# Unrolled prompt attention with overlapping rounds in a hybrid decoder step on one core

## The chip, the core and the metric

One Trainium2 chip, one of its cores. The metric is the device time of one execution in microseconds (us). Engines: TensorE (PE, with its weight loads PEld), VectorE (DVE), ScalarE (ACT), GpSimd (POOL), SyncE (SP). They run unsynchronized; each takes its own instructions in order, and semaphores hold an instruction until others have counted up. TensorE writes its results into eight PSUM banks, `pb[0]` to `pb[7]`, from which ACT and DVE read.

## The reference

One layer of a decoder for a prompt of 512 rows and 8 sample rows. An input projection makes, among others, queries, six key/value sets and gates; the prompt part of the sparse attention is what matters here (shortened):

```python
h = x @ w_in + b_in                      # queries, 3 x (keys, values), gates, merge gates
kc, vc = compress(kv[:, :, 0], ...), compress(kv[:, :, 1], ...)      # blocks of 32 positions
p_cmp = masked_softmax(q . kc)           # block branch: 16 blocks in a prompt of 512
o_cmp = p_cmp @ vc
o_sel = masked_softmax(q . k_sel) @ v_sel   # chosen blocks; in a prompt of 8 blocks all of them
o_win = masked_softmax(q . k_win) @ v_win   # sliding window of 512 positions
o = g[0] * o_cmp + g[1] * o_sel + g[2] * o_win
...
y = layer_norm(ALPHA * x + (sig(g_A) * a + sig(g_B) * b) @ w_out)
```

There are 8 heads in 2 key/value groups, and 2048 columns of each merge gate, g_A and g_B.

## The kernel before

All 520 rows (512 of the prompt, 8 of the samples) stand transposed in SBUF as a high and a low part, `xh` and `xl`. A projection of 128 columns is a unit: 16 pieces of weights, three matmuls each (`xh` by `wh`, `xl` by `wh`, `xh` by `wl`), for two halves of 260 rows, so 96 matmuls. The weights of a unit come by DMA into `wst[b]` (two buffers, b = 0 or 1), ACT copies them to `wh` (`split_hi`), DVE writes the rest to `wl` (`split_lo`), PE uses them, and ACT puts the result from two banks into `sig[b]`, from where POOL stores merge gates to HBM.

The prompt attention follows a phase of compression in which thirteen "late" units are done in pieces of an eighth, 12 matmuls (`late_fill`). Its head, L1003 to L1018: 20 eighths, 16 small transposes (the new sample rows, L1007, and the gate columns `gT`, L1011), the last 4 eighths, then waits for the copies of these.

The attention itself, L1022 to L1091, has four rounds of two heads, a round has eight steps, one for a head and a block of 128 query rows. In each step:

- PE `scores`: L1034 and L1036, scores for the chosen and the window branch, into banks 0 and 1;
- DVE `maxima` (L1954 to L1960): mask, row maxima, negated;
- ACT `exps` (L1530): exponentials to `prob`, with row sums;
- DVE `weigh` (L1990 to L1996): times the branch gate over the sum;
- PE `turn` (L1048): transposes into banks 5 and 6; ACT copies bank 5 (L1555), DVE bank 6 (`out_turned`, L2003) to `pT`;
- PE `values` (L1064, and L1057 for the block branch at the first step of a head) into bank 7; ACT takes a whole head out (L1536).

Between these, PE does one half (260 rows) of a unit of the merge gates in each step, in two parts of 24 matmuls, so that sixteen of the 32 merge gates are made inside the attention: `half_unit`, L838 to L840. ACT takes the halves out at L1565 and L1569 and splits the weights of the next unit in even steps; DVE's `split_lo` (L810) ends an even step.

A round begins with the block branch: PE block scores (L1026, 8 matmuls), DVE adds the mask, takes maxima and subtracts (L1966 to L1971, up to the semaphore `cx_ready`), ACT exponentials (L1522, `ce_ready`), DVE sums, reciprocals and gates (L1974 to L1983, `cp_ready`), PE transposes of the block probabilities (L1081, `ct_ready`) and ACT's copies of these to `pTc` (L1543, `ct_evac`), which the first `turn` waits for as it uses the same banks. On PE the scores of step 0 and one part of its gates stand between block scores and block transposes. The order is written out by hand on each engine. PE and DVE run a loop of two rounds for each key/value group, ACT a loop of three rounds and a last one.

ACT's queue ahead of round 1 is: `end_late(NCOMP)`, the scaling of the first two queries (`qs`), `end_late(NCOMP + 1)` (the gate columns `gT`), a copy of new rows, `end_late(NCOMP + 2)` (L1344 into `sig`: it waits for the last late eighth on PE), a wait for six small stores, and then `attention_round`.

Of the kernel before, what the change touches and what calls it, by code (L numbers as in the profile page):

```python
# [26 lines left out]
ALU = mybir.AluOpType  # L27
# [37 lines left out]
def build(nc, x_prompt, x_sample, cache_cmp_k, cache_cmp_v, cache_slc_k, cache_slc_v, cache_win_k,  # L65
# [5 lines left out]
    with ExitStack() as ctx:  # L71
# [252 lines left out]
        N = (8, 9)  # L324
# [22 lines left out]
        def late_tile(k):  # L347

            return T_GA + 4 + k if k < NCOMP else {NCOMP: T_GA + 14, NCOMP + 1: 36, NCOMP + 2: T_GA + 15}[k]
# [9 lines left out]
        def pair_tiles(p):  # L359

            first = 24 + 2 * p if p < 6 else 16 + 2 * (p - 6)
            return first, first + 1

        def kept_at(p):

            return {2: 0, 4: 2}.get(p) if p < 6 else 2 * p - 8
# [59 lines left out]
        def _(sp):  # L426
# [53 lines left out]
            def pair_col(p, n):  # L480

                return C_KV + (2 * p + n) * P if p < 6 else C_Q + (2 * (p - 6) + n) * P
# [16 lines left out]
            load_unit(1, 2, gate_unit(4))  # L499
            for q in (0, 1):  # L500
                quarter_free(q, LASTP)
            load_unit(0, 2, gate_unit(5))
# [57 lines left out]
            for b in range(2):  # L560
                load_unit(b, N[b], gate_unit(16 + b))
# [7 lines left out]
            with sp.Fori(1, 8) as i:  # L569
                for b in range(2):  # L570
                    load_unit(b, i + N[b], gate_unit(i * 2 + (16 + b)))
# [66 lines left out]
        def _(pool):  # L638
# [23 lines left out]
            def spill_gates(fills):  # L662

                with pool.Fori(0, 8) as i:
                    for b in range(2):
                        pool.wait_ge(evac[b], i + (fills[b] + 2))
                        pool.dma_start(gates_dram[bass.ds(i * 2 + (16 + b), 1)].rearrange("o p c -> p (o c)"),
# [11 lines left out]
            for p in range(NPAIR):  # L679
                if kept_at(p) is not None:  # L680
                    pool.wait_ge(c_done, 3 * p + 3)
                    pool.wait_ge(part_out, 5 * p + 5)
                    pool.dma_start(kept[kept_at(p):kept_at(p) + 2].rearrange("a p c -> p a c"), pair_out(p)[:, :, :]
# [14 lines left out]
            spill_gates(N)  # L698
            for b in range(2):
                pool.wait_ge(spill[b], 16 * (spills(b, N[b]) + 8))  # L700
# [127 lines left out]
        def half_unit(pe, b, n, h, part, unit_before):  # L828

            if part == 0:  # L830
                if h == 0:
                    pe.wait_ge(w_lo[b], n + 1)
                    pe.wait_ge(gh_evac, unit_before)
                else:
                    pe.wait_ge(evac[1 - b], n + (N[1 - b] - N[b] + 1 + b))
            for k in range(part * KD // 2, (part + 1) * KD // 2):
# [4 lines left out]
            if part == 1:  # L841
# [9 lines left out]
        def _(pe):  # L851
# [151 lines left out]
            late_fill(20)  # L1003
# [5 lines left out]
            pe.wait_ge(evac[0], N[0] + 1)  # L1009
# [8 lines left out]
            pe.sem_inc(pt_done, 2)  # L1018
            pe.sem_inc(pv_done, 1)
            for kvh in range(NKV):  # L1020
                with pe.Fori(0, 2) as r:
                    rnd = r + 2 * kvh  # L1022
                    pe.wait_ge(q_ready, rnd + 1)
                    for hp in range(2):
                        for rt in range(RT):
                            last = pe.matmul(pb[4][:, (hp * 4 + rt) * PBLK:(hp * 4 + rt + 1) * PBLK],  # L1026
                                             qs[:, hp, rt * P:(rt + 1) * P], pkc[:, kvh, :], start=True, stop=True)
                    last.then_inc(cs_ready, 1)

                    def scores(s):  # L1030
                        hp, rt = s // 4, s % 4
                        n = (rt + 1) * P
                        pe.wait_ge(e_done, rnd * 8 + s + 1)
                        pe.matmul(pb[0][:, 0:n], qs[:, hp, rt * P:n], kvT[:, SLC_K + kvh, 0:n],  # L1034
                                  start=True, stop=True)
                        pe.matmul(pb[1][:, 0:n], qs[:, hp, rt * P:n], kvT[:, WIN_K + kvh, 0:n],  # L1036
# [1406 lines left out]
```

## Time and profile before

| | |
|---|---|
| median of 3 runs | 1631.98 us (1631.88 to 1632.55) |
| profiled execution, its own time | 1631.56 us |
| its span | 1630.1 us |
| PE busy | 1592.5 us (98%) |
| PEld busy | 1549.4 us (95%) |
| DVE busy | 880.1 us (54%) |
| ACT busy | 556.3 us (34%) |
| granted TensorE clock, mean | 0.993 of full speed |
| its digits in the 40 slices | 9 in all but the last, which has 8 |
| attention, four rounds | 554.66 to 851.8 us |

The table is of one profiled execution. The matmuls overlap in the pipeline, each record is longer than the distance to the next, so what PE loses is read from starts, or from the idle time that the list of waits puts before an instruction. Lines with L are those of the kernel before.

### The profile page before, as it was taken

Reading aid. Unit: us, or ns where it says so; the run is one execution under the profiler, and the core shown is the slowest. Engines: PE = TensorE matmul, PEld = TensorE weight load, DVE = VectorE, ACT = ScalarE, POOL = GpSimd, SP = SyncE. Lnnn points to the kernel's source line nnn. Section 1 sums busy time; section 2 is a strip of 40 time slices with the busy share of each in tenths; the row PEclk is TensorE's granted clock in tenths of the full one; section 3 lists DMA queues with packets and bytes.
Section 4 is the critical chain, followed back from the end, with each engine's and each line's share of the span. In section 5 each row is a group of like instructions: output and inputs, shape, how many; then the busy total and the mean of one; then the engine's idle time right before and its main releaser. Section 6 shows DMA issues by size and latency. Waiting matters only on the chain.

```text
span 1630.1 us, 33973 instructions
## 1 busy us (share of the span) xinstructions
PE 1592.5 (98%) x12915; PEld 1549.4 (95%) x12915; DVE 880.1 (54%) x1550; ACT 556.3 (34%) x841; POOL 174.0 (11%) x331
## 2 busy tenths in 40 slices
PE   8999999999999999999999999999999999999995
PEld 7999999999999998999999999899999999999995
DVE  5977675554543444444435556654544444555675
ACT  4544443211111333333332333532323333333331
POOL 0000000000000000000001551462000000000000
PEclk9999999999999999999999999999999999999998
DMA  8466658868758232222218465666234444577683
GB/s 232 147 194 185 188 161 203 254 196 211 229 182 241 74 91 68 68 66 81 75 46 258 108 170 138 172 162 176 66 102 128 139 137 139 158 220 220 196 245 102
DMA packets 366979, 253.74 MB, mean 156 GB/s; under 512 B 19645, under 2 KB 353091, under 8 KB 366066
## 3 DMA queue, kind: packets, MB, share of 16 engines
q1 hardware_dynamic: 318802, 186.58, 41.3%
q0 software_dynamic: 16320, 43.11, 8.4%
q10 hardware_dynamic: 31744, 22.56, 5.0%
q8 instruction: 69, 1.13, 0.3%
q14 instruction: 44, 0.36, 0.1%
HBM read 230.73 MB, written 30.27 MB: 160 GB/s over the span
## 4 chain that ended last, share of the span: by engine, by line
PE 91%; DVE 3%; SPq 2%; DMA 1%; issue 1%; DVEq 1%; ACT 1%; ACTq 0%
PE bank L822 12%; PE bank L823 12%; PE bank L824 12%; PE bank L981 5%; PE bank L929 4%; PE bank L930 4%; PE bank L928 4%; PE bank L1277 4%; PE bank L1278 4%; PE bank L1279 4%; PE bank L838 4%; PE bank L839 4%; PE bank L840 4%; PE bank L1064 2%; PE bank L1136 1%; PE bank L1153 1%
## 5 line engine op out<-in xcount | busy, mean ns | idle before, releaser
L822 PE MATMUL bank<-xh,wh 128*128 128x260 f32 x1280 | 370.0, 289 | 0.5 <-issue 0.3
L823 PE MATMUL bank<-xl,wh 128*128 128x260 f32 x1280 | 363.4, 284 | 0.0
L824 PE MATMUL bank<-xh,wl 128*128 128x260 f32 x1280 | 363.3, 284 | 0.0
L810 DVE TENSOR_TENSOR wl<-wst,wh 128x2048 fp32r<-128x2048 f32 (+1 forms) x119 | 238.5, 2004 | 183.4 <-ACT wh L805 183.1
L805 ACT ACTIVATE wh<-wst 128x2048 fp32r<-128x2048 f32 (+1 forms) x119 | 200.5, 1685 | 183.6 <-PE bank L824 135.1
L822 PEld LDWEIGHTS bank<-xh,wh 128*128 128x128 f32 x1280 | 243.2, 190 | 3.2 <-issue 2.0
L823 PEld LDWEIGHTS bank<-xl,wh 128*128 128x128 f32 x1280 | 243.2, 190 | 0.0
L824 PEld LDWEIGHTS bank<-xh,wl 128*128 128x128 f32 x1280 | 243.1, 190 | 0.0
L838 PE MATMUL bank<-xh,wh 128*128 128x260 f32 x512 | 154.5, 302 | 0.0
L1277 PE MATMUL bank<-xh,wh 128*128 128x264 f32 (+1 forms) x512 | 147.3, 288 | 0.0
L839 PE MATMUL bank<-xl,wh 128*128 128x260 f32 x512 | 144.5, 282 | 0.0
L840 PE MATMUL bank<-xh,wl 128*128 128x260 f32 x512 | 144.5, 282 | 0.0
L823 PE MATMUL bank<-yl,wh 128*128 128x260 f32 x512 | 144.4, 282 | 0.0
L1279 PE MATMUL bank<-xh,wl 128*128 128x264 f32 (+1 forms) x512 | 144.4, 282 | 0.0
L824 PE MATMUL bank<-yh,wl 128*128 128x260 f32 x512 | 144.3, 282 | 0.0
L822 PE MATMUL bank<-yh,wh 128*128 128x260 f32 x512 | 144.3, 282 | 0.0
L1278 PE MATMUL bank<-xl,wh 128*128 128x264 f32 (+1 forms) x512 | 144.3, 282 | 0.0
L981 PE MATMUL bank<-xt,w 128*128 128x128 f32 (+1 forms) x896 | 102.3, 275 | 0.0
L981 PEld LDWEIGHTS bank<-xt,w 128*128 128x128 f32 x896 | 101.3, 192 | 0.0
L839 PEld LDWEIGHTS bank<-xl,wh 128*128 128x128 f32 x512 | 96.5, 189 | 3.1 <-issue 1.9
L838 PEld LDWEIGHTS bank<-xh,wh 128*128 128x128 f32 x512 | 96.5, 188 | 3.1 <-issue 1.9
L1277 PEld LDWEIGHTS bank<-xh,wh 128*128 128x128 f32 x512 | 96.5, 188 | 0.4
(359 smaller groups left out, 3225.8 us busy)
## 6 DMA issues: line engine op xcount, KB each, us to landing
wst<-in_w_in SPq DMA_DIRECT2D x56, 1024.0 KB, 6.1
wst<-in_w_out SPq DMA_DIRECT2D x32, 1024.0 KB, 5.9
wst<-in_w_in SPq DMA_DIRECT2D x40, 512.0 KB, 4.0
merge_gates<-sig POOLq DMA_DIRECT2D x32, 260.0 KB, 2.3
sig<-merge_gates POOLq DMA_DIRECT2D x32, 260.0 KB, 2.9
stage<-in_cache_cmp_k SPq DMA_DIRECT2D x64, 128.0 KB, 3.1
stage<-in_cache_cmp_k ACTq DMA_DIRECT2D x64, 128.0 KB, 3.3
stage<-in_cache_cmp_v SPq DMA_DIRECT2D x64, 128.0 KB, 3.3
```

The costliest lines, as they stand in the source:

```text
L805: act.activation(wh[:, b, 0:k], wst[:, b, 0:k], ACT.Copy).then_inc(w_hi[b], 1)
L810: dve.tensor_tensor(wl[:, b, 0:k], wst[:, b, 0:k], wh[:, b, 0:k].bitcast(F32), ALU.subtract).then_inc(w_lo[b], 1)
L822: pe.matmul(bank[:, 0:HALF], wh[:, b, k, :], hi[:, rows], start=(at == 0), stop=False)
L823: pe.matmul(bank[:, 0:HALF], wh[:, b, k, :], lo[:, rows], start=False, stop=False)
L824: last = pe.matmul(bank[:, 0:HALF], wl[:, b, k, :], hi[:, rows], start=False, stop=end)
L838: pe.matmul(bank, wh[:, b, k, :], xh[:, k, rows], start=(k == 0), stop=False)
L839: pe.matmul(bank, wh[:, b, k, :], xl[:, k, rows], start=False, stop=False)
L840: last = pe.matmul(bank, wl[:, b, k, :], xh[:, k, rows], start=False, stop=(k == KD - 1))
L981: last = pe.matmul(pb[6][:, 0:width], w1[:, j, :], xt[:, par, j, 0:width], start=(j == 0), stop=(j == CB - 1))
L1277: pe.matmul(bank[:, 0:width], wh[:, b, k, :], xh[:, k, rows], start=(k == 0), stop=False)
L1278: pe.matmul(bank[:, 0:width], wh[:, b, k, :], xl[:, k, rows], start=False, stop=False)
L1279: last = pe.matmul(bank[:, 0:width], wl[:, b, k, :], xh[:, k, rows], start=False, stop=(k == KD - 1))
```

## The change

The rounds of the attention are unrolled to one run of 32 steps, and the block branch of a round is done inside the round before. In words, engine by engine:

- PE: `block_scores_of(rnd + 1)` stands behind the values of step 4 of round rnd, `turn_blocks(rnd + 1)` behind those of step 6, and the scores of the next round's first step come before the last gate parts of this one. Block scores take the unscaled queries `qT`, since `qs` still holds those of the running round. In step 7 `turn` waits for the copies of the next round's block transposes (`ct_evac`).
- Head of round 1: two of the last late eighths now follow the small transposes, then block scores and the first scores, then the last four eighths, then the block transposes.
- DVE: `block_rows` (with the scale in it) follows `weigh` in step 4, ahead of that step's `split_lo`; `block_weights` follows `weigh` in step 5.
- ACT: `block_exps` opens step 5, queries are scaled and turned blocks copied in step 6; in every step the copy of bank 5 now comes before the exponentials of the next step, not behind.
- Sixteen merge gates stay in the attention (ATT = 16), and NPAIR stays 10; tables for other values of these are written in general form and give what they gave, and SP and POOL have the same instructions in the same order.

```diff
+        ATT = 16
+        NA = (8, 9)
+        N = tuple(n - (8 - ATT // 2) for n in NA)
+        STEPS = 32
+        SPU = STEPS // ATT
...
-            late_fill(20)
+            late_fill(18)
...
-            late_fill(4)
+            pe.sem_inc(pt_done, 2)
+            pe.sem_inc(pv_done, 1)
+
+            def block_scores_of(rnd):
+
+                for hp in range(2):
+                    for rt in range(RT):
+                        last = pe.matmul(pb[4][:, (hp * 4 + rt) * PBLK:(hp * 4 + rt + 1) * PBLK],
+                                         qT[:, rnd * 2 + hp, rt * P:(rt + 1) * P], pkc[:, rnd // 2, :], start=True, stop=True)
+                last.then_inc(cs_ready, 1)
...
+            def turn_blocks(rnd):
+
+                pe.wait_ge(cp_ready, rnd + 1)
+                for hp in range(2):
+                    for rt in range(RT):
+                        last = pe.transpose(pb[5 + hp][0:PBLK, rt * P:(rt + 1) * P], pcmp[:, hp, rt, :], ident[:, :])
+                last.then_inc(ct_ready, 1)
+
+            def turn(g):
+
+                rt = g % 4
+                pe.wait_ge(p_ready, g + 1)
+                if g == 0:
+                    pe.wait_ge(ct_evac, 1)
+                if g % 8 == 7 and g < STEPS - 1:
+                    pe.wait_ge(ct_evac, g // 8 + 2)
...
+            late_fill(2)
             pe.wait_ge(new_out, 2)
             pe.wait_ge(gates_out, 1)
+            pe.wait_ge(q_back, 16)
             pe.sem_inc(phase, 2)
...
-                    scores(0)
-                    pe.wait_ge(evac[1], N[1] + 1)
-                    gates(0, 0)
-                    pe.wait_ge(cp_ready, rnd + 1)
...
+            block_scores_of(0)
+            scores(0)
+            late_fill(4)
+            turn_blocks(0)
+            for g in range(STEPS):
+                if g + 1 < STEPS:
+                    scores(g + 1)
+                gate_part(pe, g, 0)
+                turn(g)
+                gate_part(pe, g, 1)
+                values(g)
+                if g % 8 == 4 and g + 8 < STEPS:
+                    block_scores_of(g // 8 + 1)
+                if g % 8 == 6 and g + 8 < STEPS:
+                    turn_blocks(g // 8 + 1)
...
+            act.wait_ge(cx_ready, 1)
+            block_exps()
+            exps(0)
+            turned_blocks(0)
+            for g in range(STEPS):
+                rnd, s = g // 8, g % 8
+                n = (s % 4 + 1) * P
+                if s == 5 and rnd < 3:
+                    act.wait_ge(cx_ready, rnd + 2)
+                    block_exps()
+                act.wait_ge(pt_ready, g + 1)
+                act.wait_ge(pv_done, g + 1)
+                act.activation(pT[:, 0, 0:n], pb[5][:, 0:n], copy).then_inc(pt_evac[0], 1)
+                if s == 4 or g == 0:
+                    if g > 0:
+                        out_heads(rnd * 2)
+                elif s == 0:
+                    out_heads(rnd * 2 - 1)
+                if g + 1 < STEPS:
+                    exps(g + 1)
+                if s == 6 and rnd < 3:
+                    scale_queries(rnd + 1)
+                out_gate(g)
+                if s == 6 and rnd < 3:
+                    turned_blocks(rnd + 1)
+            out_heads(7)
...
+                    dve.scalar_tensor_tensor(cgrp[:, hp * 4:hp * 4 + 4], pb[4][:, hp * 64:hp * 64 + 64].rearrange("p (r n) -> p r n", r=RT),
+                                             SCALE, cmask[:, :, :], ALU.mult, ALU.add)
...
+            block_rows(0)
+            maxima(0)
+            block_weights(0)
+            weigh(0)
+            for g in range(STEPS):
+                rnd, s = g // 8, g % 8
+                if g + 1 < STEPS:
+                    maxima(g + 1)
+                out_turned(g)
+                if g + 1 < STEPS:
+                    weigh(g + 1)
+                if s == 4 and rnd < 3:
+                    block_rows(rnd + 1)
+                if s == 5 and rnd < 3:
+                    block_weights(rnd + 1)
+                a, b, n, h, place = gate_step(g)
+                if h == 0 and place == 0:
+                    split_lo(dve, 1 - b, NA[1 - b] + (a + 1) // 2)
```

How the instructions stand at the two places. PE at the head of round 1, before: `kvT` and `gT` are turned through the identity, `pkc` are the block keys, `qs` the scaled queries, `pcmp` the block probabilities; rows of late and gate matmuls are left out.

```order
L1011 MATMUL bank<-ident,gT 128x24 [waits evac0]
L1011 MATMUL bank<-ident,gT 128x24 x3
...
L1026 MATMUL bank<-pkc,qs 128x16 [waits q_ready]
L1026 MATMUL bank<-pkc,qs 128x16 x7
...
L1034 MATMUL bank<-kvT,qs 128x128 [waits e_done]
L1036 MATMUL bank<-kvT,qs 128x128
...
L838 MATMUL bank<-xh,wh 128x260 [waits gh_evac]
...
L1081 MATMUL bank<-ident,pcmp 16x128 [waits pt_evac0,cp_ready]
```

The same place on PE now; L830 to L832 are the late matmuls of the new file, L1057 its block transposes.

```order
L1038 MATMUL bank<-pkc,qT 128x16 [waits q_back,new_out,gates_out]
L1038 MATMUL bank<-pkc,qT 128x16 x7
L1049 MATMUL bank<-kvT,qs 128x128 [waits e_done,q_ready]
L1050 MATMUL bank<-kvT,qs 128x128
L830 MATMUL bank<-xh,wh 128x260
...
L832 MATMUL bank<-xh,wl 128x260
L1057 MATMUL bank<-ident,pcmp 16x128 [waits cp_ready]
L1057 MATMUL bank<-ident,pcmp 16x128 x7
L1049 MATMUL bank<-kvT,qs 128x256 [waits e_done]
```

Block scores and scores moved in front of the last four late eighths, and nothing stands between these and the block transposes. ACT at the same place now (L1363 is `out_tile`, L1541 the block exponentials, L1550 those of a step):

```order
L1363 ACTIVATE gT<-bank,bias 128x260
L1530 ACTIVATE tmp<-bank 8x512 [waits new_turned]
L1363 ACTIVATE sig<-bank,bias 128x260 [waits spill1,w_used1]
L1363 ACTIVATE sig<-bank,bias 128x260
L1541 ACT_TABLE_LOAD [waits cx_ready]
L1541 ACTIVATE pcmp<-pcmp 128x128 [waits new_stored]
L1550 ACTIVATE prob,stat<-bank,stat 128x128 [waits pt_done,mx_ready]
```

ACT computes the same in the same order here as before; only the wait for `cx_ready` stands one instruction earlier. DVE from step 4 to step 5 of a round now, where the block branch of the next round has come in (L1978 to L1983 `block_rows`; before they stood at the head of a round, ahead of the maxima of step 0):

```order
L2025 TENSOR_SCALAR prob<-prob,stat 128x256 x2
L1978 SCALAR_TENSOR_TENSOR pcmp<-bank,cmask 128x64 [waits cs_ready]
L1978 SCALAR_TENSOR_TENSOR pcmp<-bank,cmask 128x64
L1981 TENSOR_REDUCE stat<-pcmp 128x8
L1983 TENSOR_TENSOR pcmp<-pcmp,stat 128x128
L818 TENSOR_TENSOR wl<-wst,wh 128x2048 [waits w_hi1]
L2004 TENSOR_TENSOR bank<-bank,causal 128x128 [waits s_ready]
L2004 TENSOR_TENSOR bank<-bank,causal 128x128
L2008 TENSOR_REDUCE stat<-bank 128x1 x2
L2010 TENSOR_SCALAR stat<-stat 128x2
L2033 COPY pT<-bank 128x256 [waits pv_done,pt_done]
```

The four instructions of `block_rows` stand between the weights of step 5 and the weight split, with the maxima of step 6 and the copy of step 5's turned probabilities behind them.

## Rows read from the trace of the kernel before

**Rows 1.** PE's waits, whole span: for whom, us in total, times, longest.

```profile
PE bank L1206 <- DVE osacc L2163: 2.3, 2, 1.7
PE bank L1081 <- DVE pcmp L1983: 2.0, 4, 0.5
PE bank L960 <- DVE tmp L1910: 2.0, 1, 2.0
...
PE bank L1206 <- DVE stage8r L2155: 1.6, 1, 1.6
PE bank L1048 <- ACT tmp L1543: 1.5, 4, 0.4
```

**Rows 2.** Timeline of PE, round 1's head: start, us, instruction, [idle before <- releaser].

```profile
547.06 1.47 PE L1007 MATMUL bank<-ident,kvT 128*8 128x128 f32 x12
...
548.82 0.39 PE L822 MATMUL bank<-xh,wh 128*128 128x260 f32 x1
...
554.66 1.85 PE L1026 MATMUL bank<-pkc,qs 128*128 128x16 f32 x16
...
559.65 0.28 PE L840 MATMUL bank<-xh,wl 128*128 128x260 f32 x1
560.43 1.04 PE L1081 MATMUL bank<-ident,pcmp 128*16 128x128 f32 x8 [0.50 <-DVE pcmp L1983]
561.31 0.60 PE L1034 MATMUL bank<-kvT,qs 128*128 128x256 f32 x2
561.75 0.59 PE L1036 MATMUL bank<-kvT,qs 128*128 128x256 f32 x2
562.72 0.41 PE L1048 MATMUL bank<-ident,prob 128*128 128x128 f32 x2 [0.38 <-ACT tmp L1543]
```

**Rows 3.** Timeline of ACT over the same stretch.

```profile
543.39 0.82 ACT L1344 ACTIVATE gT<-bank,bias 128x260 f32<-128x260 f32 x2
...
554.95 0.85 ACT L1344 ACTIVATE sig<-bank,bias 128x260 f32<-128x260 f32 x2 [5.79 <-PE bank L824]
555.81 1.28 ACT L1522 ACT_TABLE_LOAD   x1
557.67 0.31 ACT L1522 ACTIVATE pcmp<-pcmp 128x128 f32<-128x128 f32 x1 [0.58 <-DVE pcmp L1971]
```

**Rows 4.** Timeline of DVE over the same stretch.

```profile
549.78 0.27 DVE L1928 COPY gnat<-bank 128x96 f32<-128x96 f32 x1
...
556.55 0.35 DVE L1966 TENSOR_TENSOR pcmp<-bank,cmask 128x64 f32<-128x64 f32 x2 [6.08 <-PE bank L1026]
...
557.55 0.49 DVE L1954 TENSOR_TENSOR bank<-bank,causal 128x128 f32<-128x128 f32 x2
...
558.76 0.28 DVE L1974 TENSOR_REDUCE stat<-pcmp 128x8 f32<-128x128 f32 x1
```

**Rows 5.** Timeline of PE, round 2: scores of step 6, turn and values of step 5.

```profile
676.94 0.81 PE L1034 MATMUL bank<-kvT,qs 128*128 128x384 f32 x2
...
681.09 0.60 PE L1048 MATMUL bank<-ident,prob 128*128 128x128 f32 x4
...
684.40 1.05 PE L1064 MATMUL bank<-pT,vn 128*128 128x128 f32 x8
```

**Rows 6.** Timeline of DVE, round 2: split of step 4, maxima of step 6, copy of step 5.

```profile
674.59 2.29 DVE L810 TENSOR_TENSOR wl<-wst,wh 128x2048 fp32r<-128x2048 f32 x1 [0.64 <-ACT wh L805]
678.43 0.50 DVE L1954 TENSOR_TENSOR bank<-bank,causal 128x128 f32<-128x128 f32 x2 [1.54 <-PE bank L1036]
...
680.10 0.17 DVE L1960 TENSOR_SCALAR stat<-stat 128x2 f32<-128x2 f32 x1
681.73 0.43 DVE L2003 COPY pT<-bank 128x256 f32<-128x256 f32 x1 [1.46 <-PE bank L1048]
```

**Rows 7.** Two stretches: us, busy (instructions) of PE, PEld, DVE, ACT, POOL, clock, DMA.

```profile
418.80:422.20 3.40, 3.40 (x17) 3.40 (x17) 3.40 (x12) 0.00 (x0) 0.00 (x0) 0.51 0.70 222
1043.50:1047.00 3.50, 3.50 (x31) 3.50 (x31) 1.12 (x5) 0.00 (x0) 3.07 (x6) 1.00 0.83 176
```

More of the change, by code:

```diff
@@ L347, in late_tile @@
         def late_tile(k):
[L349 removed]
+            return T_GA + FIRST_LATE + k - (k > NCOMP) if k != NCOMP + 1 else 36
         def spilled_units():
@@ L826, in unit, with gate_step, gate_part @@
                 last.then_inc(w_used[b], 1)
-        def half_unit(pe, b, n, h, part, unit_before):
+        def gate_step(g):
+            a, at = g // SPU, g % SPU
+            b = a % 2
+            return a, b, NA[b] + a // 2, at // (SPU // 2), at % (SPU // 2)
+        def gate_part(pe, g, second):
+            a, b, n, h, at = gate_step(g)
+            part = 2 * at + second
             if part == 0:
@@ L832, in half_unit @@
                     pe.wait_ge(w_lo[b], n + 1)
[L833 to L836, printed above, removed]
+                    pe.wait_ge(gh_evac, a + 1)
+                    if a == 0:
+                        pe.wait_ge(evac[1], n + 2)
+                elif a > 0:
+                    pe.wait_ge(evac[1 - b], NA[1 - b] + (a - 1) // 2 + 2)
+            for k in range(part * KD // SPU, (part + 1) * KD // SPU):
                 bank, rows = pb[2 + h][:, 0:HALF], halves[h]
@@ new lines, in turn @@
+            def turn(g):
[5 more added lines that the diff above has]
+                    pe.wait_ge(ct_evac, g // 8 + 2)
+                for br, ready in ((0, pt_ready), (1, pt_done)):
+                    if g > 0:
+                        pe.wait_ge(pt_evac[br], g + 1)
+                    for kt in range(rt + 1):
+                        last = pe.transpose(pb[5 + br][:, kt * P:(kt + 1) * P],
+                                            prob[:, g % 2, br * SEQ + kt * P:br * SEQ + (kt + 1) * P], ident[:, :])
+                    last.then_inc(ready, 1)
@@ new lines, in values @@
+            def values(g):
+                kvh, hp, rt = g // 16, g // 4 % 2, g % 4
+                if rt == 0:
+                    pe.wait_ge(o_evac, g // 4 + 1)
+                    pe.matmul(pb[7][:, :], pvc[:, kvh, :], pTc[:, hp, :], start=True, stop=False, skip_group_check=True)
+                for br in range(2):
+                    pe.wait_ge(pt_evac[br], g + 2)
+                for br in range(2):
+                    for kt in range(rt + 1):
+                        end = rt == RT - 1 and br == 1 and kt == rt
+                        last = pe.matmul(pb[7][:, rt * P:(rt + 1) * P], vn[:, br * 2 + kvh, kt, :],
+                                         pT[:, br, kt * P:(kt + 1) * P], start=False, stop=end, skip_group_check=True)
+                last.then_inc(pv_done, 1)
@@ new lines, in weigh @@
+            def weigh(g):
+                head, rt, par = g // 4, g % 4, g % 2
+                n = (rt + 1) * P
+                den = stat[:, 24 + 2 * par:26 + 2 * par]
+                dve.wait_ge(e_done, g + 2)
+                dve.reciprocal(den, den)
+                dve.drain()
+                dve.tensor_tensor(den, den, gnat[:, rt, head, 1:3], ALU.mult)
+                dve.drain()
+                for br in range(2):
+                    row = prob[:, par, br * SEQ:br * SEQ + n]
+                    last = dve.tensor_scalar(row, row, stat[:, 24 + 2 * par + br:25 + 2 * par + br], None, ALU.mult)
+                last.then_inc(p_ready, 1)
```

285 lines of the change are left out of this document (93 added, 192 removed).

## The prediction

> **What bounds the kernel now.** The first view to read is the page's table of busy time: TensorE (PE) is busy for 98% of the span, so a change pays only where PE waits or runs at the lower clock, and a moved instruction that keeps its length pays nothing. The second is the list of PE's waits [rows 1]. The attention owns two of its lines, four waits each, one per round: 2.0 us in total before L1081, the transposes of the block probabilities, and 1.5 us before L1048, the first turned step. Nothing else in the four rounds makes PE wait. The third is the timeline of PE through the head of round 1 [rows 2]: late parts to 554.66, block scores, scores of step 0, half a gate half, then the two pauses. By starts, which is what PE really loses: L1081 comes 0.78 us after the last gate matmul, where two gate matmuls stand 0.12 apart, so 0.66 is lost; L1048 comes 0.97 after the second score's first start, where 0.44 is that score's own length (the first took 561.31 to 561.75), so 0.53 is lost. Together 1.19 us a round, 4 x 1.19 = 4.8 us in all: 0.29% of the time, and the most that overlapping the rounds can give.
>
> **The change part by part.** The work of PE is the same: sixteen gates, 32 steps, four block scores, four block transposes and 24 late parts. It is put in another order, and the steps of a round are no longer closed off from the next.
>
> Rounds 2 to 4 gain. Block scores now follow step 4 of the round before, and block transposes step 6, so DVE and ACT have two steps for a chain that had 5.8 us between 554.66 and 560.43 [rows 2]. Both pauses go: 3 x 1.19 = -3.57 us. What is late next there? I walked step 4 to step 7 with the row times of round 2. DVE is the narrow place: behind the new block rows on its queue stand a weight split of 2.29 us, the maxima of step 6 and the copy of the turned probabilities for which PE's values of step 5 wait. Block scores would start at 676.94, where now the scores do [rows 5], and take 1.7 us, so the scores begin at 678.65. DVE sees them 1.9 after their start (554.66 to 556.55), at 678.83; its block rows take 1.0 (556.55 to 557.55, where the next instruction starts) to 679.83, the split to 682.1, the maxima 678.43 to 680.27 = 1.84 to 683.9, the copy 0.43 to 684.3. PE's turn of step 5 comes 4.15 after its scores (676.94 to 681.09), at 682.8, and its values 3.31 later, at 686.1. DVE is done 1.8 us ahead [rows 2, 4 to 6]. The same walk gives queries scaled 2 us before the next round's scores, and the turned blocks copied 2 us before step 7. I cost these at nothing; the cover is the gate half on PE, and if 1.8 us of it were gone each further microsecond would count three times.
>
> The entry to round 1 loses. Before, PE had block scores, scores and half a gate half to do after the late parts, 554.66 to 559.77, while the chain to the weights ran. Now block scores and scores go in front of the last four late parts, and the block transposes stand directly behind these. DVE's half of the chain is done early, but ACT's is not: on its queue the block exponentials stand behind the output of that last late unit, which needs PE's last late matmul. So from 554.66, on the old axis: ACT takes the output at 554.95 to 555.80, loads the exp table to 557.09, and does the exponentials, which no longer wait for DVE, in 0.31 to 557.40 [rows 3]; DVE's block weights began at 558.76 in the old run and let PE start at 560.43, 1.67 later [rows 2, 4], and one signal from ACT to DVE (0.03) comes on top: PE starts at 559.10. PE stands still for 559.10 - 554.66 = 4.44 us, in place of 1.19. The second pause of round 1 goes, since ACT copies the turned blocks while PE does scores and gates: +4.44 - 1.19 = +3.25 us.
>
> The head ahead of it costs nothing. Two late parts move behind the transposes at L1007, so these and the gT transposes are wanted 2 x 1.46 = 2.9 us earlier (four parts take 548.82 to 554.66). L1007 would start at 544.1, and gT is ready at 543.39 + 0.82 = 544.2; twelve of the sixteen transposes, which together take 1.76 (547.06 to 548.82), stand before the four that need it: covered by about 1.2. The last of the copies that block scores wait for ends 1.2 us after the late parts resume (550.05 against 548.82) [rows 2 to 4], and 2.9 us of late parts still lie in front of it. One more late burst starts; 48 matmuls took 5.84 where 48 x 0.12 is 5.76, so +0.1.
>
> DVE's block rows scale while they add (one instruction for one), ACT's copy now precedes the exponentials of the next step; both stand on engines that idle beside the gates. Bounds: 0 to 0.3 us, as the shortest cover above is 1.2; I take 0. Unrolling takes PE's, ACT's and DVE's loop jumps and two of three table loads away. PE's list has no wait at a jump of the rounds, where block scores are first in line [rows 1]: I take 0. The Trainium skill, Runtime: NRT & Kernel Launch, section Instruction fetch mechanics, says that a taken branch to code outside the fetched blocks stalls an engine and that unrolling is preferred for that reason; by that rule the sum would be lower by each stall, but no row of PE shows one, so the measurement decides for 0 here.
>
> Sum at full clock: -3.57 + 3.25 + 0.1 = **-0.2 us**.
>
> Then the clock. The head and all four rounds ran at the full 2.4 GHz: the page's digits of the granted clock there are all 9. The trace has three stretches of some 3.4 us at half, 1.2 GHz, each behind a wait of PE: of 2.0 us at L960, of 1.7 at L1206 and of 1.8 at another line; a wait of 1.6 at L1206 had none behind it [rows 1, 7]. In such a stretch of 3.4 us PE began 17 matmuls, against 31 in 3.5 us at full speed, so 13 x 0.12 = 1.6 us less work, 1.5 where some of it lies in the wait. A wait of 4.44 us is longer than any of these. Ends: 0 (clock kept) and 3.0 (two such stretches in a row, since this wait is over twice as long); I take **+1.5**, the row of a single wait. Besides, the three later waits are moved by a microsecond, and the wait of 1.6 shows that such a wait does not always bring the low clock: one stretch more or fewer is 1.5 us either way, at zero on balance.
>
> Total: -0.2 + 1.5 = +1.3. The profiled run took 1631.56 us (span 1630.1), 0.42 below the median of three, 1631.98; the sum is a difference, so it goes on the median: **1633.3 us**.
>
> **The rivals.**
> *The clock holds, or a later low stretch goes.* Then 1631.8, or 1630.3 with one of the later ones gone. For it: waits near 1.6 to 1.8 us fall on either side. Against: 4.4 us is far from that edge.
> *Two low stretches at the entry.* 1634.8, by the upper end above.
> *The entry is covered (faster).* If the exponentials could start before the late unit's output, all four pauses would go: 1631.98 - 4.8 + 0.1 = 1627.3. For it: DVE's block rows are ready six microseconds early. Against: ACT takes its instructions in order, and in the new order the table load still stands behind the sig output.
> *A new wait inside the rounds (slower).* The place is DVE at step 5 of rounds 1 to 3: block rows, split, maxima and copy in one queue, with PE's values behind the copy. It decides from a slip of 1.8 us on; each microsecond beyond costs 3 us, so 2 beyond gives 1639.3, and then the waits are near 2 us and low clock may follow, 3 x 1.5 more, some 1644. For it: DVE is the engine that receives the added work between two steps. Against: every term of the walk is a measured row, and DVE waits for PE in the next step.
>
> **How the numbers follow.** Two measurements of this kernel can be told apart from about 0.2%, 3.3 us: below 1628.7 is faster, above 1635.2 slower. Forecast 0.50 (own range 1631.5 to 1635.5); clock holds or a later stretch goes 0.17, same; two stretches 0.13, of which half is above the bound with the entry a little longer; entry covered 0.10, faster; new wait 0.10, slower. The forecast's own upper edge adds 0.03 or so to slower. So faster 0.10, same 0.70, slower 0.20. The range leaves out the two outer rivals: 1629.0 (no low clock, and two later stretches gone would be 1628.8) to 1636.5 (two stretches, one more later: 1636.3).
>
> **What would show it.** In the list of waits the old lines of two times four must become one line, the block transposes behind DVE's weights, once, about 4.3 us, and the first turned step must be gone. Each later round should be 1.2 us shorter than it was. On ACT the table load must start within 1.2 us of PE's last late matmul and the exponentials directly behind it. The granted clock must fall to half once, at that wait. I am wrong if PE waits for the copies of turned probabilities in steps 5 to 7, if the entry wait is under 2 us, or if the head shows a wait at block scores.

## The result, and the profile after

The changed kernel took 1637.42 us (median of seven runs, 1634.55 to 1638.51) against 1631.88 for the kernel before (seven runs, 1628.17 to 1633.33): the ratio is 1.0033, with a 95% interval of 1.0022 to 1.0045. It is 0.3% slower, and the runs of the two kernels do not overlap. The forecast was 1633.3 with 1629.0 to 1636.5; the time lies 0.9 above the range. The profiled execution after took 1637.5 us, its span is 1636.0 (before 1630.1), its mean granted clock 0.991.

PE's list of waits after, which answers to [rows 1] (engine, line, what released it: us in total, times, longest):

```profile
engine line waited for: us in total, times, longest us
...
PE bank L1057 <- DVE pcmp L1996: 4.2, 1, 4.2
PE bank L1225 <- DVE stage8r L2193: 3.9, 3, 1.9
...
```

The block transposes (L1081 before, L1057 now) wait once instead of four times, the first turned step (L1048 before, L1072 now) not at all, and no other line of the attention is in the list. Outside the attention one line has grown: L1225 (L1206 before) waits for `stage8r`, 3.9 us in three times, where it was 1.6 in one.

The timelines at the entry to round 1 answer to [rows 2 to 4] (start us, us, engine line operation, then the idle time before it and its releaser). PE's, from its last late matmul to the block transposes:

```profile
556.92 0.28 PE L832 MATMUL bank<-xh,wl 128*128 128x260 f32 x1
561.39 1.11 PE L1057 MATMUL bank<-ident,pcmp 128*16 128x128 f32 x8 [4.19 <-DVE pcmp L1996]
```

ACT's timeline in that wait:

```profile
557.33 0.84 ACT L1363 ACTIVATE sig<-bank,bias 128x260 f32<-128x260 f32 x2 [10.92 <-PE bank L832]
558.19 1.28 ACT L1541 ACT_TABLE_LOAD   x1
559.48 0.31 ACT L1541 ACTIVATE pcmp<-pcmp 128x128 f32<-128x128 f32 x1
```

DVE's timeline, the first and the last of its steps between ACT and PE:

```profile
559.83 0.29 DVE L1988 TENSOR_REDUCE stat<-pcmp 128x8 f32<-128x128 f32 x1 [6.50 <-ACT pcmp L1541]
...
561.04 0.29 DVE L1996 TENSOR_TENSOR pcmp<-pcmp,stat 128x128 f32<-128x128 f32 x1
```

PE's last late matmul, ACT's output of it, the table load, the exponentials and DVE's weights follow each other with nothing beside them. From 556.92 to 561.39 PE starts nothing: 4.47, of which 0.12 is the usual distance of two matmuls.

The clock is the other part. A low stretch, or half-clock stretch, is one in which PE was granted half the clock; in the trace's clock records those spoken of below are 3.41 us long, a few of them twice that. Stretches of 3.4 us after, with the busy time and count of each engine and, behind POOL's, the clock granted to PE; they answer to [rows 7]:

```profile
core 0: us, PE busy (x) PEld busy (x) DVE busy (x) ACT busy (x) POOL busy (x), PEclk, DMA share, GB/s
...
558.80:562.20 3.40, 0.81 (x8) 0.68 (x9) 2.00 (x11) 1.68 (x6) 0.20 (x1) 1.00 0.20 78
562.20:565.60 3.40, 3.40 (x15) 3.04 (x13) 1.26 (x5) 1.06 (x2) 0.00 (x0) 0.50 0.00 0
...
606.60:610.00 3.40, 3.40 (x24) 2.72 (x23) 0.41 (x3) 0.39 (x2) 0.00 (x0) 1.00 0.00 0
610.00:613.40 3.40, 3.40 (x13) 2.71 (x12) 3.25 (x6) 0.31 (x1) 0.00 (x0) 0.50 0.00 0
613.40:616.80 3.40, 3.40 (x31) 3.40 (x31) 1.49 (x4) 1.22 (x4) 0.00 (x0) 1.00 0.85 221
...
682.80:686.20 3.40, 3.40 (x24) 2.87 (x24) 1.90 (x5) 0.31 (x1) 0.00 (x0) 1.00 0.00 0
753.40:756.80 3.40, 3.40 (x24) 2.50 (x23) 0.21 (x1) 1.25 (x2) 0.00 (x0) 1.00 0.00 0
756.80:760.20 3.40, 3.40 (x10) 2.19 (x10) 2.66 (x5) 0.31 (x1) 0.00 (x0) 0.50 0.00 0
1042.40:1045.80 3.40, 1.64 (x15) 1.55 (x14) 3.31 (x6) 1.06 (x1) 1.97 (x5) 1.00 0.54 134
```

PE fell to 1.2 GHz (0.50) behind the entry wait, as forecast, and twice more inside the rounds, at 610.0 and 756.8. There it had not waited at all: it is busy 3.40 of 3.40 us in the stretch ahead of each. In the stretch that begins at 1042.4, in which PE still waits until 1044.4, it kept 2.4 GHz; the low stretch that the kernel before had behind that wait, from 1040.1 on, is gone. PE's timeline at the first of the two:

```profile
605.81 0.28 PE L858 MATMUL bank<-xh,wl 128*128 128x260 f32 x1
606.02 1.12 PE L1081 MATMUL bank<-tmp,pvc 16*128 16x512 f32 x2
607.07 0.71 PE L1087 MATMUL bank<-pT,vn 128*128 128x128 f32 x4
607.62 1.86 PE L1038 MATMUL bank<-pkc,qT 128*128 128x16 f32 x16
609.33 0.97 PE L1049 MATMUL bank<-kvT,qs 128*128 128x384 f32 x2
610.09 1.49 PE L1050 MATMUL bank<-kvT,qs 128*128 128x384 f32 x2
```

Between two gate halves stand, with no pause, matmuls on 16 rows (L1081), the values (L1087), the sixteen matmuls of 16 columns that are now the next round's block scores (L1038), and scores. Before, the block scores stood behind the values of step 7, which have no 16-row matmuls in front. Below, a seam is the place in rounds 1 to 3 where the next round's block scores stand, and a seam falls when PE goes to half clock there.

Both programs have 12915 matmuls, so times can be compared at the same count, where both have done the same total. From the 4000th (489 us, in the late parts) to the 8000th (1010 us, past the attention) the kernel before takes 520.7 us and the changed one 525.2: +4.5. The part ahead gives +0.1, the part behind +1.3: one new wait of 1.94 us at L1225 and smaller differences of 0.8 in all, less 1.5 for one low stretch fewer. Sum +5.9, the difference of the spans.

### The profile page after: what moved, and what is told of

It is laid out like the page before. It is cut to its first block, busy times and chain, and to the rows that moved or that the text cites. A ratio compares the mean times of both kernels' runs of the same rounds, so it can differ in the third digit from the quotient of the medians.

```text
span 1636.0 us, 33704 instructions
## 1 busy us (share of the span) xinstructions
PE 1595.4 (98%) x12915; PEld 1552.0 (95%) x12915; DVE 881.9 (54%) x1550; ACT 550.9 (34%) x839; POOL 173.5 (11%) x331
## 4 chain that ended last, share of the span: by engine, by line
PE 88%; SPq 4%; DVE 3%; DMA 2%; ACTq 1%; issue 1%; ACT 1%; DVEq 0%
PE bank L830 11%; PE bank L831 11%; PE bank L832 11%; PE bank L999 5%; PE bank L947 4%; PE bank L948 4%; PE bank L946 4%; PE bank L856 4%; PE bank L857 4%; PE bank L858 4%; PE bank L1296 4%; PE bank L1297 4%; PE bank L1298 4%; PE bank L1087 2%; PE bank L1155 1%; PE bank L1172 1%
## 5 line engine op out<-in xcount | busy, mean ns | idle before, releaser
L830 PE MATMUL bank<-xh,wh 128*128 128x260 f32 x1280 | 369.7, 289 | 0.6 <-issue 0.3
L832 PE MATMUL bank<-xh,wl 128*128 128x260 f32 x1280 | 362.7, 283 | 0.0
L830 PEld LDWEIGHTS bank<-xh,wh 128*128 128x128 f32 x1280 | 242.7, 190 | 3.2 <-issue 2.1
L832 PEld LDWEIGHTS bank<-xh,wl 128*128 128x128 f32 x1280 | 242.7, 190 | 0.0
L832 PE MATMUL bank<-yh,wl 128*128 128x260 f32 x512 | 144.4, 282 | 0.0
L830 PE MATMUL bank<-yh,wh 128*128 128x260 f32 x512 | 144.4, 282 | 0.0
L856 PEld LDWEIGHTS bank<-xh,wh 128*128 128x128 f32 x512 | 97.7, 191 | 3.6 <-issue 2.5
L858 PEld LDWEIGHTS bank<-xh,wl 128*128 128x128 f32 x512 | 97.4, 190 | 0.0
```

The lines of the kernel that those rows point to most:

```text
L830: pe.matmul(bank[:, 0:HALF], wh[:, b, k, :], hi[:, rows], start=(at == 0), stop=False)
L832: last = pe.matmul(bank[:, 0:HALF], wl[:, b, k, :], hi[:, rows], start=False, stop=end)
L856: pe.matmul(bank, wh[:, b, k, :], xh[:, k, rows], start=(k == 0), stop=False)
L858: last = pe.matmul(bank, wl[:, b, k, :], xh[:, k, rows], start=False, stop=(k == KD - 1))
```

## The experiments

The theory: at full clock the change is near zero, as forecast, and the loss is low clock, brought on by the entry wait and by the row of small matmuls. The main rival: the low stretches are chance, or follow from the entry, and have nothing to do with where the block scores stand.

### Taking the entry wait away

ACT does the block exponentials and those of step 0 ahead of the last late output:

```diff
-            end_late(NCOMP + 2)
-            act.wait_ge(new_stored, 16 * 6)
...
             block_exps()
             exps(0)
+            end_late(NCOMP + 2)
+            act.wait_ge(new_stored, 16 * 6)
             turned_blocks(0)
```

> One move on ACT: the first round's block exponentials and the exponentials of step 0 stand ahead of the output of the last late unit instead of behind it. Theory (the entry wait of 4.2 us is ACT's order alone, and the half-clock stretch behind it comes from that wait): PE's wait before the first block transposes falls from 4.2 us to under 0.3, the stretch of half clock at the entry goes, and the time falls by 4.4 + 1.6 = 6.0 us against the changed kernel, to about 1631.4; the half-clock stretches inside the rounds stay. Rival (the wait only moves, to the first gate part behind the late unit's output or to the copies of turned blocks): PE waits 2 us or more at one of these, and the time stays above 1635.

Measured: 1630.56 us (twelve runs), 0.9998 of the kernel before [0.9989, 1.0006]. L1057 is gone from PE's waits. Windows of this kernel (columns as in those of after), at the entry and at the seams of rounds 2 to 4:

```profile
559.00:562.40 3.40, 3.40 (x31) 3.40 (x30) 1.70 (x6) 0.68 (x3) 0.01 (x1) 1.00 0.20 78
604.00:607.40 3.40, 3.40 (x26) 3.05 (x25) 3.25 (x6) 0.31 (x1) 0.00 (x0) 1.00 0.00 0
676.70:680.10 3.40, 3.40 (x10) 2.23 (x9) 3.25 (x7) 0.31 (x1) 0.00 (x0) 0.51 0.00 0
751.80:755.20 3.40, 3.40 (x13) 2.70 (x12) 3.25 (x6) 0.31 (x1) 0.00 (x0) 0.51 0.00 0
```

The entry runs at full clock, and two seams fall again, though not the same two as after the change (there the first and the third). So the stretches in the rounds do not come from the entry. The same experiment shows the mechanism that the prediction named for the entry, ACT's order.

### Taking the block scores out of the row

PE does them between the step's first gate part and its turn:

```diff
                 gate_part(pe, g, 0)
+                if g % 8 == 4 and g + 8 < STEPS:
+                    block_scores_of(g // 8 + 1)
                 turn(g)
                 gate_part(pe, g, 1)
                 values(g)
-                if g % 8 == 4 and g + 8 < STEPS:
-                    block_scores_of(g // 8 + 1)
```

> One move on PE: the block scores of the next round stand in step 4 behind the first gate part instead of behind that step's values, so that 24 gate matmuls stand on either side of them. Theory (two half-clock stretches inside the rounds, behind stretches in which PE never waits but does the 16-row matmuls L1081, the few values of a first step and the 16-column block scores in a row): no half-clock stretch inside the rounds, the entry wait and its stretch unchanged, and up to 2 x 1.6 = 3.2 us less than the changed kernel, about 1634.2. Rival (the stretches come from elsewhere, or the clock is no part of the loss): one or two stretches stay inside the rounds and the time stays within 1 us of the changed kernel's 1637.4.

Measured: 1631.29 us (eleven runs), 1.0005 [0.9995, 1.0016], that is 3 us less than expected. In the profiles the attention (4000th to 8000th matmul) is 3.5 us shorter than after the change, near the 3.2 expected; 2.8 more come from behind it, where the longer wait at L1225 is gone, and 1.1 from ahead. Windows of this kernel at the entry and at the three block scores, which begin at 601.70, 674.70 and 747.69:

```profile
561.40:564.80 3.40, 3.40 (x14) 3.12 (x13) 1.42 (x5) 1.01 (x2) 0.00 (x0) 0.51 0.00 0
600.00:603.40 3.40, 3.40 (x32) 3.40 (x31) 0.52 (x3) 0.00 (x0) 0.00 (x0) 1.00 0.00 0
672.20:675.60 3.40, 3.40 (x32) 3.40 (x31) 1.24 (x5) 0.00 (x0) 0.00 (x0) 1.00 0.05 20
749.00:752.40 3.40, 3.40 (x30) 3.40 (x30) 1.09 (x5) 2.66 (x7) 0.00 (x0) 1.00 0.02 5
```

The same matmuls, only moved: no seam falls (the clock stays full from 564.7 to 1039.2), and the entry stretch stays.

### Both moves

> Both moves, on ACT and on PE. Theory: no wait and no half-clock stretch in the attention, all of the 4.8 us of the old seams is gained: about 1627.5, or 1629.5 if the wait of 1.9 us that the changed kernel had in the later sample stage (L1225) stays. Rival (the unrolled attention costs something of its own): at or above the 1631.9 of the kernel before.

Measured: **1624.5 us** (five runs, 1622.99 to 1627.77), 0.9966 of the kernel before [0.9953, 0.9979]: faster than both kernels. The profiled run has no half-clock stretch between the ramp at its start and its last 15 us. Its windows at the entry and behind the three block scores:

```profile
558.00:561.40 3.40, 3.40 (x31) 3.40 (x30) 1.60 (x6) 0.68 (x3) 0.15 (x1) 1.00 0.20 78
597.70:601.10 3.40, 3.40 (x29) 3.26 (x29) 1.48 (x7) 3.05 (x7) 0.00 (x0) 1.00 0.02 5
670.70:674.10 3.40, 3.40 (x29) 3.26 (x29) 1.49 (x7) 3.06 (x7) 0.00 (x0) 1.00 0.00 0
743.70:747.10 3.40, 3.40 (x29) 3.26 (x29) 1.50 (x7) 3.06 (x7) 0.00 (x0) 1.00 0.02 5
```

The median lies 3.0 us below the expectation. Of the 8.6 us between the profiled spans of this kernel and of the one before, 5.0 lie in the attention, near the 4.8 expected; the rest lies outside it, where that profile had three low stretches and this one has none. A second profile, since one clean run could be chance:

> Both moves (exponentials first on ACT, block scores between the first gate half and the turn) once more for a second profile. Theory: again no half-clock stretch anywhere in the attention, so its length is the same within 0.3 us; behind the three later waits near 417, 1033 and 1124 us any number from 0 to 3, 1623 to 1628 us. Rival: the clean attention was chance, then one or two seams fall and the attention is 1.7 us longer for each.

Measured: 1626.47 us. The attention is clean again and 0.04 us from the first. Of the 3.5 us more, 2.4 lie behind it, with two stretches behind later waits, at 1036.2 and 1128.4, and 1.0 ahead of it.

### More block scores, in the row and out of it

The block scores of rounds 2 to 4 are computed twice into the same bank, in the changed kernel:

```diff
-                for hp in range(2):
+                for hp in (range(2) if rnd == 0 else (0, 1, 0, 1)):
```

> The changed kernel with the block scores of rounds 2 to 4 computed twice, the same results again. Theory (light work in a row brings the clock down): 3 x 1.7 = 5.1 us of matmuls more, and a half-clock stretch of 3.4 us behind each of the three, one or two more than now, so 5.1 + 1.6 to 3.2 = 6.7 to 8.3 us more, 1644 to 1646. Rival (the stretches have nothing to do with the block scores): 5.1 us more and the same number of stretches, about 1642.5.

Measured: 1645.95 us (one run, as each time below). All three seams fall, and each for twice as long; two windows of this kernel, at the first one:

```profile
607.90:611.30 3.40, 3.40 (x15) 3.10 (x15) 0.64 (x3) 0.00 (x0) 0.00 (x0) 0.50 0.00 0
611.30:614.70 3.40, 3.40 (x11) 2.49 (x11) 3.33 (x5) 0.31 (x1) 0.00 (x0) 0.51 0.00 0
```

The same doubling with both moves in place:

> Both moves (exponentials first on ACT; block scores between the first gate half and the turn) and the block scores of rounds 2 to 4 computed twice there, 16 more matmuls of 16 columns in each. Theory A (it is the row of light kinds, 16-row matmuls, values, block scores and scores back to back, that brings the clock down; block scores alone between a gate half and the turn do not, even 3.4 us of them): no half-clock stretch in the attention, 3 x 1.7 = 5.1 us more than the 1624.5 of both moves, 1629.6. Theory B (16-column matmuls bring it down wherever they stand, when there are enough of them): a stretch behind each of the three, another 3 x 1.6 us or more, 1634 to 1637.

Measured: 1630.98 us, nearer to A (1629.6) than to B, but neither was right: one of the three places fell. PE's timeline of this kernel there:

```profile
595.74 3.88 PE L1038 MATMUL bank<-pkc,qT 128*128 128x16 f32 x32
599.46 0.67 PE L1072 MATMUL bank<-ident,prob 128*128 128x128 f32 x2
```

So a row of the 16-column matmuls alone can come before a fall too; which neighbours it has shifts how often.

### Which neighbour it is

The exponentials first, and the block scores one step earlier, behind the sixteen values of step 3 and ahead of scores, as the kernel before had them at its rounds' heads:

```diff
-                if g % 8 == 4 and g + 8 < STEPS:
+                if g % 8 == 3 and g + 8 < STEPS:
                     block_scores_of(g // 8 + 1)
```

> The exponentials first on ACT, and the block scores of rounds 2 to 4 one step earlier, behind the values of step 3. There they stand between sixteen values and the scores of step 5, as they stood at the heads of the rounds in the kernel before, and no longer behind the 16-row matmuls with which step 4's values begin; no gate matmul is between them and either neighbour. Theory (the row from the 16-row matmuls through the block scores brings the clock down): no half-clock stretch at the three seams, 1624.5 us give or take one stretch of 1.5 at a later wait. Rival (block scores next to scores, without gate matmuls between, are enough): two of the three seams fall, as in the kernel with the exponentials first alone, 1627.5 to 1630.5 us.

> The same kernel once more, since where the clock falls varies from one execution to the next: by the theory again none at the three seams, 0 of 6 in both; by the rival about 4 of 6.

Measured: 1623.68 and 1624.82 us; none of six seams fell. The row in PE's timeline of the second one:

```profile
591.20 1.95 PE L1087 MATMUL bank<-pT,vn 128*128 128x128 f32 x16
592.98 1.86 PE L1038 MATMUL bank<-pkc,qT 128*128 128x16 f32 x16
594.68 0.68 PE L1049 MATMUL bank<-kvT,qs 128*128 128x256 f32 x2
```

Here too no gate matmul lies between values, block scores and scores. So the lack of gate matmuls on either side is not enough to make a seam fall; what the row of step 4 has more is the 16-row matmuls ahead. That these are the reason is not shown by itself: the row of step 4 also has fewer values (4 against 16) and wider scores (384 columns against 256).

But the rest of that row does not make PE fall without the block scores. The kernel before has it at steps 0 and 4 of each round, here at the first step 4:

```profile
640.16 1.12 PE L1057 MATMUL bank<-tmp,pvc 16*128 16x512 f32 x2
641.22 0.71 PE L1064 MATMUL bank<-pT,vn 128*128 128x128 f32 x4
641.76 0.81 PE L1034 MATMUL bank<-kvT,qs 128*128 128x384 f32 x2
```

None of these sixteen places in its two profiles has a low stretch. So the seams fall with the block scores and that row together; which part of the row is needed stays open.

### Another way round the entry wait

The first block transposes go behind the scores of step 1 and the first gate part of step 0:

```diff
             late_fill(4)
-            turn_blocks(0)
             for g in range(STEPS):
                 ...
                 gate_part(pe, g, 0)
+                if g == 0:
+                    turn_blocks(0)
                 turn(g)
```

> The changed kernel with the first block transposes moved behind the scores of step 1 and the first half of the gate of step 0, so that PE has about 3.9 us of work (24 gate matmuls at 0.12 us, four score matmuls) while ACT gets to the block exponentials. Theory: the wait of 4.2 us shrinks to about 0.5 to 1 us at the block transposes, no half-clock stretch follows it there, those behind the block scores of rounds 2 to 4 stay as chance has them (0 to 3): 3.4 + 1.6 us less, about 1630 to 1632.5. Rival: what the entry waits for moves along with PE (the chain starts only when PE has begun the step), then the wait stays near 4 us and the time at 1634 to 1638.

Measured: 1639.06 us. The expectation failed: the wait moved along, as the rival had it, though for another reason than the rival's, and the time lies 1.1 above the rival's range, with all three seams fallen. From PE's list of waits of this kernel:

```profile
PE bank L1049 <- ACT prob L1551: 3.3, 1, 3.3
...
PE bank L1072 <- ACT tmp L1561: 1.2, 1, 1.2
```

The scores of step 1 need the score banks, which ACT's exponentials of step 0 still read, and these stand behind the same table load and late output. I had counted as cover an operation that waits for the same queue. The second wait is the pause before the first turn, back from the kernel before. Of the two edits tried, only the one on ACT took the wait away.

### Both kernels once more

No edit in either.

> The changed kernel once more, unaltered, for a second profile. Theory: the wait of about 4.2 us at the first block transposes and the half-clock stretch behind it are there again; the half-clock stretches behind the block scores of rounds 2 to 4 are a matter of the execution, 0 to 3 of them and not always at the same rounds; the wait of 1.9 us at L1225 near 1114 us, behind a staging copy that waited for gathered pages, is not there again. Time 1634 to 1638.5 us, 1.5 us for each half-clock stretch more or fewer. Rival: all places are fixed by the kernel, then the stretches fall at the same two seams, the wait at L1225 is there, and the time is 1637.5.

> The kernel before once more, unaltered. Theory: the attention has no half-clock stretch in it; of the three waits of PE near 2 us in other stages (near 416, 1038 and 1130 us) any number from 0 to 3 is followed by one, so the span at full clock is the same and the time differs by 1.5 us per stretch from the 1631.5 with three. Rival: the three stretches are fixed by the waits, then they are at the same three places and the time is within 0.5 us of 1631.5.

The changed kernel: 1634.95 us. The entry wait (4.2) is there, the low stretch at it is twice as long this time and begins within the wait; the first and the third seam fall, the same two as in the first profile; the longer wait at L1225 (1.94) is gone. These two profiles alone would allow fixed places for the seams, as the rival had it; that the second and third fell with the exponentials first speaks against it. Windows of this execution at the entry and at the two seams:

```profile
559.70:563.10 3.40, 1.48 (x8) 0.92 (x9) 2.01 (x11) 1.01 (x5) 0.00 (x0) 0.50 0.20 78
563.10:566.50 3.40, 3.40 (x13) 3.03 (x12) 1.19 (x4) 1.06 (x2) 0.00 (x0) 0.50 0.00 0
610.90:614.30 3.40, 3.40 (x12) 2.61 (x11) 3.25 (x6) 0.31 (x1) 0.00 (x0) 0.50 0.00 0
...
757.70:761.10 3.40, 3.40 (x9) 2.19 (x9) 2.51 (x5) 0.31 (x1) 0.00 (x0) 0.51 0.00 0
```

The kernel before: 1630.6 us, no low stretch in the attention, and two behind its three later waits where the first profile had three.

### All of it in one table

The 4000th to the 8000th matmul (the two kernels with doubled block scores have 48 matmuls more and are left out). Behind it the same less the low clock: 1.71 us for each low stretch in which PE is busy (half of 3.41), and 2.45 for the long one of the changed kernel's second profile (half of 6.83 less the 1.9 of it that lies in the wait).

| kernel | us | low stretches | less low clock |
|---|---|---|---|
| before, two profiles | 520.7, 520.8 | 0, 0 | 520.7, 520.8 |
| changed, two profiles | 525.2, 525.9 | entry and 2 seams, both | 520.1, 520.0 |
| block scores apart | 521.8 | entry | 520.1 |
| exponentials first | 519.2 | 2 seams | 515.8 |
| both moves, two profiles | 515.7, 515.8 | 0, 0 | 515.7, 515.8 |
| one step earlier, two profiles | 515.9, 515.9 | 0, 0 | 515.9, 515.9 |
| transposes behind the gate | 527.5 | entry and 3 seams | 520.6 |

The last column has three values: 520.7, the kernel before; 520.1, unrolled with the entry wait (and 520.6 with that wait split in two); 515.8, without it. Everything between them and the measured column is the number of low stretches. The attention is 4.5 to 5.1 us longer after the change, which is the 5.5 by which the medians differ within what the later stages scatter.

## Why the prediction was wrong

- **The pauses of rounds 2 to 4** (-3.57): right. Block scores came every 74.24 us before and come every 73.00 with both moves, 1.24 a round where 1.19 was said.
- **The entry** (4.44 us): right, by cause and by size, 4.47 less 0.12. The exponentials first take away 4.3 (520.1 to 515.8). The rival "entry covered", 4.7 us below before, is what both moves reach in the attention: 5.0.
- **The new wait at DVE's step 5** and **the head** (at nothing): right. No such line is in PE's waits.
- **The sum at full clock** (-0.2): measured -0.6 (520.7 to 520.1); three rounds at -1.24 and 4.35 in place of 1.19 at the entry make that.
- **The clock** (+1.5, bounds 0 to 3.0): this term failed. It measured 3 x 1.71 = 5.1 in the first profile, 2.45 + 2 x 1.71 = 5.9 in the second; of the 5.1, 1.7 are the stretch at the entry that was forecast and 3.4 are the two seams. (The long stretch at the entry in the second profile is what the rival "two low stretches at the entry" had.) The failing sentence is an early one: "a moved instruction that keeps its length pays nothing". I looked for low clock only behind waits, since all three stretches of before stood behind one (the first of them is in [rows 7]). The block scores keep their 1.86 us in the new place, but in that row PE's clock falls, and the dense gate matmuls behind it run at half speed. I had the new order in front of me and gave no term to it. No rival had this mechanism either: the one for new waits named low clock only as a follow-up to a wait.
- **The later waits, "at zero on balance"**: +1.4 in the profiled run, from a wait of 1.94 us at L1225 and smaller ones, less a stretch. PE's timeline at that wait:

```profile
1116.43 0.36 PE L1225 MATMUL bank<-khl,pTs 128*128 128x256 f32 x1 [1.94 <-DVE stage8r L2193]
```

  DVE's timeline, with the copy that PE waited for at its end:

```profile
1112.06 2.29 DVE L818 TENSOR_TENSOR wl<-wst,wh 128x2048 fp32r<-128x2048 f32 x1 [3.06 <-ACT wh L813]
1114.27 0.88 DVE L1793 SCALAR_TENSOR_TENSOR u<-bank,bias,sig 128x260 f32<-128x260 f32 x2
1115.07 1.22 DVE L2193 TENSOR_TENSOR stage8r<-stage,khl 128x1024 fp32r<-128x1024 f32 x1
```

  ACT's timeline, the weight copy that DVE's split waited for:

```profile
1110.11 1.92 ACT L813 ACTIVATE wh<-wst 128x2048 fp32r<-128x2048 f32 x1 [2.76 <-issue]
```

  DVE goes from the weight split through a gate's output to the copy without a pause; ACT's copy of the pages (L1667) waited 0.38 for their DMA, but it was done at 1114.20, before DVE was free, so that DMA does not decide the wait. The split was late because ACT's weight copy was, which stood behind issues of page transfers on ACT's queue. In the second profile the split begins 1.4 us earlier, and PE waits 0.25. No other profile has this wait at that length; why ACT was late there once was not found out.
- **The range**: forecast and profile differ by 4.6 us (1.3 against 5.9): 3.6 clock in the attention, 1.4 later stages, -0.4 at full clock. Its top, 1636.3, had two low stretches at the entry and one later; with two seams added it would have held the 1637.4. The second profile's 1634.95 lies inside the range with the same two seams fallen: there the number would have been right by luck, with the same mechanism missing.
- **What was to show it**: one line of waits at the block transposes, the table load close behind PE's last late matmul (0.99 us from the end of the 0.28 that it took), no pause at the first turn: all there. "The granted clock must fall to half once" was the point that told against it.

## What to carry to other kernels

When work of PE is put in another order, look at what now stands back to back: small matmuls that cost little where they were can bring the granted clock down in a new place (1.7 us each time here), and then the dense matmuls behind them pay. When an engine is unrolled to overlap, walk every queue that the moved work stands in, and what else waits for the same instruction: here the place of two pieces of work on ACT decided 4.3 us, and a cover on PE that needed the same ACT work was none. Where the clock is part of the sum, take a second profile before trusting where a low stretch falls.

## What the hardware showed that was not expected

**The clock fell with PE busy throughout.** With the block scores behind step 4's values, 9 of 12 seams fell (2, 2, 2 and 3 of three in four profiles), all nine without idle time between PE's records in the 3.4 us ahead (two of them shown above, 606.6 to 610.0 and 753.4 to 756.8). With them between gate half and turn 0 of 9 fell, behind step 3's values 0 of 6, at the kernel before's heads 0 of 6; doubled, 3 of 3 in the row and 1 of 3 between gate half and turn. Busy is said of the records, whose ends are modelled: they show that PE did not pause, not how much of it worked. The sixteen matmuls of 16 columns start 0.12 us apart, the same distance as the gates' matmuls of 260 columns. The Trainium skill, TensorE: Matmul & The Clock Gate, in the table of its section "Why this matters for your kernels", ties a drop in the middle of a kernel to idle gaps of PE between bursts. The entry wait agrees with that, with a low stretch in 5 of 5 profiles in which the wait was 3.3 us or longer; the seams show that a gap is not needed.

**The same wait has a low stretch behind it in one execution and none in another.** Over all 13 profiles (both kernels and the experiments): the wait near 417 us (1.5 to 2.3 us) had one 4 times, the wait of 1.75 near 1038 seven times, the wait of 1.76 near 1130 seven times. These stretches fit the 4 to 7 us by which the runs of one kernel differ here: of 23 runs of the kernel before, the three with a mean granted clock of 0.996 took 1628.2 to 1629.6 us, the five with 0.993 took 1631.5 to 1633.8, and one stretch changes that mean by 0.001 (half of 3.41 in 1630). So single runs of 1623 and of 1628 can be the same kernel, as they are with both moves. The Trainium skill, TensorE: Matmul & The Clock Gate, Part 1: The HAM clock gate (the "warmup" mystery), says of a kernel's start that the number of slow matmuls there varies from run to run; the trace agrees, with 13 and 47 matmuls started before the clock first rose in the two profiles of the changed kernel.
